# Stick-breaking attention of a two-layer encoder: product on GpSimd, factor kept in PSUM, turns of both heads together, sample moved

### What is the reference?

```python
def stick_breaking(q, k, v, q_pos, k_pos):
    z = jnp.einsum('bqhd,bkhd->bhqk', q, k) * (D_HEAD ** -0.5)
    mask = k_pos[None, :] < q_pos[:, None]
    log_stay = jnp.where(mask, jax.nn.log_sigmoid(-z), 0.0)
    csum = jnp.cumsum(log_stay, axis=-1)
    after = csum[..., -1:] - csum
    w = jnp.where(mask, jnp.exp(jax.nn.log_sigmoid(z) + after), 0.0)
    return jnp.einsum('bhqk,bkhd->bqhd', w, v)

def even_mixer(...):
    ...
    # prompt: stick_breaking in blocks of 128 queries; sample: 32 queries over 512 cached keys and its own 32
    u = jax.nn.gelu(u); vb = rms_norm(jax.nn.gelu(vb), gb); gated = spatial_gate(u, vb, ws, bs, ...)
    return jnp.concatenate([att, gated], axis=-1) @ w_out
```

### Which lines change?

`stay` in SBUF is dropped: ScalarE makes `sg` first, and then writes sigmoid(-z) over z in PSUM, one head at a time; VectorE's scan reads it there, and z's buffer is free for step `it + 2` only once step `it` is scanned. The product goes to GpSimd, both heads in one instruction. VectorE takes over the copy of head 1's turned tile, ScalarE keeps head 0's. TensorE turns both heads one after the other, and then does the value product. The sample's two steps stand between blocks 3 and 4.

```diff
+        STEPS += [(8, [0, 1, 2, 3], PAST, TS), (8, [0, 1, 2, 3], 0, PAST)]
         for b_, old in ((4, 384), (5, 384), (6, 512), (7, 512)):
             for p_ in range(4):
                 STEPS += [(b_, [p_], old, (b_ + 1) * P - old), (b_, [p_], 0, old)]
-        NP = len(STEPS)
-        STEPS += [(8, [0, 1, 2, 3], PAST, TS), (8, [0, 1, 2, 3], 0, PAST)]
         NS = len(STEPS)
+        ORDER = [0, 1, 2, 3, 8, 4, 5, 6, 7]
...
                 if it < NS:
                     if it >= 2:
-                        pe.wait_ge(a_sg, it - 1)
+                        pe.wait_ge(a_sc, SCANS[it - 2])
...
                 if 0 <= it - 3 < NS:
-                    pe_w_turns(pe, it - 3, 0)
+                    for e in range(2):
+                        pe_w_turns(pe, it - 3, e)
                 if 0 <= it - 4 < NS:
                     pe_w_v(pe, it - 4)
-                if 0 <= it - 3 < NS:
-                    pe_w_turns(pe, it - 3, 1)
...
             for it in range(NS + 6):
+                if 0 <= it - 3 < NS:
+                    dst, src = w_out(dve, it - 3, 1)
+                    dve.tensor_copy(dst, src).then_inc(a_pt[1], 1)
...
-                    dve.wait_ge(a_st, it + 1)
                     if kept_free(it):
-                        dve.wait_ge(a_w, 2 * kept_free(it))
+                        dve.wait_ge(a_w, kept_free(it))
                     if not newest(it):
                         dve.wait_ge(a_sc, SCANS[it - 1])
                     for e in range(2):
+                        dve.wait_ge(a_st, 2 * it + e + 1)
                         for c in range(0, columns(it), w):
                             at_e = x[:, e, c0 + c:c0 + c + w]
-                            dve.tensor_tensor_scan(at_e[:, ::-1], stay[it % 2][:, e, c:c + w][:, ::-1],
+                            dve.tensor_tensor_scan(at_e[:, ::-1], zps(it)[:, e, c:c + w][:, ::-1],
...
-                    n = columns(it)
-                    dve.wait_ge(a_sg, it + 1)
-                    for e in range(2):
-                        dve.wait_ge(a_sc, SCANS[it] - (n // w if e == 0 and b < 8 else 1 if e == 0 else 0))
-                        sge = sg[it % 5][:, e, 0:n]
-                        dve.tensor_tensor(sge, sge, x[:, e, c0 + 1:c0 + 1 + n], ALU.mult).then_inc(a_w, 1)
...
-                    if it >= 2:
-                        act.wait_ge(a_sc, SCANS[it - 2])
-                    act.activation(stay[it % 2][:, :, 0:n], z, ACT.Sigmoid, scale=-1.0).then_inc(a_st, 1)
                     act.activation(sg[it % 5][:, :, 0:n], z, ACT.Sigmoid).then_inc(a_sg, 1)
+                    act.wait_ge(a_sg, it + 1)
+                    for e in range(2):
+                        act.activation(z[:, e, :], z[:, e, :], ACT.Sigmoid, scale=-1.0).then_inc(a_st, 1)
                 if 0 <= it - 3 < NS:
-                    for e in range(2):
-                        dst, src = w_out(act, it - 3, e)
-                        act.activation(dst, src, ACT.Copy).then_inc(a_pt[e], 1)
+                    dst, src = w_out(act, it - 3, 0)
+                    act.activation(dst, src, ACT.Copy).then_inc(a_pt[0], 1)
+
+        def pool_stick(pool):
+            for s in range(NS):
+                n = columns(s)
+                x, c0 = kept_at(s)
+                w = sg[s % 5][:, :, 0:n]
+                pool.wait_ge(a_sc, SCANS[s])
+                pool.tensor_tensor(w, w, x[:, :, c0 + 1:c0 + 1 + n], ALU.mult).then_inc(a_w, 1)
```

More of the change, by code:

```diff
@@ L131, in build_encoder @@
         kept = [at(f"kept{i}", o_h + 18432 + 8224 * i, [P, 2, 2 * QC + 3]) for i in range(2)]
-        stay = [at(f"stay{i}", o_h + 36864 + 4096 * i, [P, 2, QC]) for i in range(2)]
         wT = [at("wT0", o_z + 20 * ZB, [P, 2, QC]), at("wT1", o_e + 13952, [P, 2, QC])]
@@ L843, in build_encoder @@
         a_tn, a_pt = [sem("a_tn0"), sem("a_tn1")], [sem("a_pt_act"), sem("a_pt_dve")]
-        a_pv, a_o, att_a = sem("a_pv"), sem("a_o"), sem("att_a")
+        a_pv, a_o = sem("a_pv"), sem("a_o")
         def zps(s):
@@ L889, in pe_stick @@
                     if it >= 2:
-                        pe.wait_ge(a_sg, it - 1)
-                    if it < NP:
+                        pe.wait_ge(a_sc, SCANS[it - 2])
+                    if STEPS[it][0] < 8:
                         pe_z(pe, it)
@@ L944, in pe_w_turns @@
             n = columns(s)
-            pe.wait_ge(a_w, 2 * s + e + 1)
+            pe.wait_ge(a_w, s + 1)
             if s >= 1:
@@ L957, in pe_w_v @@
             pe.wait_ge(a_pt[1], s + 1)
-            if b >= 2 and ps[0] == 0 and newest(s):
-                pe.wait_ge(a_o, b - 1)
+            q = ORDER.index(b)
+            if q >= 2 and ps[0] == 0 and newest(s):
+                pe.wait_ge(a_o, q - 1)
             for n, p in enumerate(ps):
@@ L971, in pe_w_v @@
                         m = P if b < 8 else TS
-                        mm = pe.matmul(PS[64 * e:64 * e + 64, 6 + b % 2, p * m:(p + 1) * m], v, x,
+                        mm = pe.matmul(PS[64 * e:64 * e + 64, 6 + q % 2, p * m:(p + 1) * m], v, x,
                                        start=(newest(s) and kt == 0 and (b < 8 or p == 0)),
@@ L995, in dve_stick @@
             for it in range(NS + 6):
+                if 0 <= it - 3 < NS:
+                    dst, src = w_out(dve, it - 3, 1)
+                    dve.tensor_copy(dst, src).then_inc(a_pt[1], 1)
                 s = it - 5
-                if 0 <= s < NS and (s + 1 == NS or STEPS[s + 1][0] > STEPS[s][0]):
+                if 0 <= s < NS and (s + 1 == NS or STEPS[s + 1][0] != STEPS[s][0]):
                     b = STEPS[s][0]
@@ L1001, in dve_stick @@
                     dve.tensor_copy(Z[:, EQ:EQ + 4, c0:c0 + m],
-                                    PS[:, 6 + b % 2, 0:4 * m].rearrange("p (k q) -> p k q", k=4))\
-                       .then_inc(a_o if b < 8 else att_a, 1)
+                                    PS[:, 6 + ORDER.index(b) % 2, 0:4 * m].rearrange("p (k q) -> p k q", k=4))\
+                       .then_inc(a_o, 1)
                 if it < NS:
@@ L1807, in _ @@
                 split(u)
+            pool_stick(pool)
             for u in range(U_EOUT + 2, U_F0):
@@ L1834, in _ @@
             act.wait_ge(out_k, 32)
-            act_mix(act, 1, [0, 1, 2, 3, 12, 13, 14, 15], att_a, 1, out_v, 32)
+            act_mix(act, 1, [0, 1, 2, 3, 12, 13, 14, 15], a_o, 9, out_v, 32)
             act_pre_ffn(act, 1)
@@ L1905, in _ @@
             pe_stick(pe)
-            pe.wait_ge(att_a, 1)
+            pe.wait_ge(a_o, 9)
             pe_outproj(pe, U_EOUT, J_EOUT, 1)
```

### What does the profiler show before the change?

One profiled execution on the slowest core, in us unless ns is written; L12 is line 12 of the kernel. 1 busy time (PEld: TensorE's weight loads), 2 busy tenths in 40 slices (PEclk: granted clock), 3 DMA queues, 4 the chain that ended last, 5 costly groups with the idle time before them and its releaser, 6 DMA issues.

```text
span 2646.6 us, 38780 instructions
## 1 busy us (share of the span) xinstructions
PE 2557.3 (97%) x16477; PEld 2411.1 (91%) x16477; DVE 1220.0 (46%) x1624; ACT 610.5 (23%) x889; POOL 1006.8 (38%) x854
## 2 busy tenths in 40 slices
PE   6999999899999999999989999899999999999998
PEld 6998865899999999999969987569999999999998
DVE  5224399534332433333468886554433243333324
ACT  3100078321100000010238801552210000001000
POOL 4333200154333444433442333773433344443341
PEclk8999999999999999999999998999999999999999
DMA  5101120211111111111040112103111111111101
GB/s 199 48 33 34 48 98 1 83 48 33 48 48 48 48 48 33 46 48 48 21 142 17 48 49 39 15 1 114 33 48 48 48 48 48 33 46 48 48 32 66
DMA packets 96246, 134.14 MB, mean 51 GB/s; under 512 B 16369, under 2 KB 81969, under 8 KB 95634
## 3 DMA queue, kind: packets, MB, share of 16 engines
q1 hardware_dynamic: 92466, 114.35, 13.7%
q10 hardware_dynamic: 3680, 18.36, 1.7%
HBM read 113.16 MB, written 18.73 MB: 50 GB/s over the span
## 4 chain that ended last, share of the span: by engine, by line
PE 84%; DVE 7%; ACT 5%; issue 3%; DMA 0%; another core or an unknown queue 0%; SPq 0%; POOL 0%; DVEq 0%; ACTq 0%
PE PS L246 76%; ACT reach L1310 4%; DVE kept L1015 2%; PE PS L1261 2%; PE PS L1290 2%; PE PS L1230 1%; DVE sg L1024 1%; DMA xtok<-in_x_prompt 0%; DVE score L1396 0%; DVE h L425 0%; DVE diag L434 0%; PE PS L622 0%; PE PS L1146 0%; PE PS L1130 0%; DVE rstd L395 0%
## 5 line engine op out<-in xcount | busy, mean ns | idle before, releaser
L1788 POOL TENSOR_TENSOR w_sp<-stage,ones 128x512 fp32r<-128x512 f32 x372 | 385.2, 1068 | 1521.5 <-PE PS L246 1471.3
L246 PE MATMUL PS<-h,w_sp 128*128 128x352 f32 (+1 forms) x5256 | 871.7, 325 | 27.3 <-POOL w_sp L1792 14.2
L246 PEld LDWEIGHTS PS<-h,w_sp 128*128 128x128 f32 (+1 forms) x5256 | 854.6, 189 | 34.8 <-issue 15.8
L246 PE MATMUL PS<-hid,w_sp 128*128 128x352 f32 x4608 | 749.0, 323 | 0.0
L246 PEld LDWEIGHTS PS<-hid,w_sp 128*128 128x128 f32 x4608 | 744.7, 188 | 0.0
L246 PE MATMUL PS<-hz,w_sp 128*128 128x352 f32 x3456 | 567.7, 323 | 0.0
L246 PEld LDWEIGHTS PS<-hz,w_sp 128*128 128x128 f32 x3456 | 558.6, 188 | 0.0
L1792 POOL TENSOR_TENSOR w_sp<-stage,w_sp 128x512 fp32r<-128x512 f32 x372 | 526.2, 1449 | 0.0
L337 DVE TENSOR_TENSOR xT<-PS,xT 128x1056 f32<-128x1056 f32 x248 | 311.5, 1256 | 345.2 <-PE PS L246 345.2
L303 ACT ACTIVATE rbuf<-rbuf 128x1056 f32<-128x1056 f32 x64 | 69.7, 1088 | 1234.2 <-DVE rbuf L327 1234.2
L327 DVE SCALAR_TENSOR_TENSOR rbuf<-PS,rstd 128x1056 f32<-128x1056 f32 x64 | 80.5, 1257 | 505.4 <-PE PS L246 505.3
(11 more groups left out here) (264 smaller groups left out, 1578.4 us busy)
## 6 DMA issues: line engine op xcount, KB each, us to landing
stage<-in_w_ffn SPq DMA_DIRECT2D x64, 1024.0 KB, 5.1
stage<-in_w_in_even SPq DMA_DIRECT2D x9, 1024.0 KB, 5.0
stage<-in_w_in_odd SPq DMA_DIRECT2D x9, 1024.0 KB, 4.8
x_spill<-xT ACTq DMA_DIRECT2D x2, 4224.0 KB, 13.8
xT<-x_spill ACTq DMA_DIRECT2D x2, 4224.0 KB, 13.1
xtok<-in_x_prompt SPq DMA_DIRECT2D x8, 512.0 KB, 8.0
stage<-in_w_out_even SPq DMA_DIRECT2D x4, 1024.0 KB, 8.9
stage<-in_w_out_odd SPq DMA_DIRECT2D x4, 1024.0 KB, 4.7
```

What stands on the lines that cost most here:

```text
L246: mm = pe.matmul(out[0:m, c, :], lhs, rhs(k, b)[:, c * CH:(c + 1) * CH], start=(i == 0 and n == 0), stop=(i == nk - 1 and n == 2))
L1788: pool.tensor_tensor(w_sp[:, s, 0, q:q + 512], stage[:, s, q:q + 512], ones[:, 0:1].to_broadcast([P, 512]), ALU.mult).then_inc(w_hi_done, 1)
```

### How long did it take before?

| | |
|---|---|
| Time, median of 3 runs | 2649.55 us (2648.91 to 2650.23) |
| The profiled execution | 2648.54 us, span 2646.6 us |
| Granted clock, mean | 0.985 |
| PE busy, whole span | 2557.3 us (97%) |
| DVE, ACT, POOL busy | 1220.0, 610.5, 1006.8 us |
| 440 to 460 us: PE, PEld busy | 19.54, 12.03 us |
| 440 to 460 us: DVE, ACT, POOL busy | 20.00, 16.11, 0.00 us |

### What happened to the run time?

The kernel needs nearly the same time, 0.27% less.

The changed kernel takes 2643.69 us, median of 9 runs (2640.28 to 2647.88), against 2650.77 us (2648.91 to 2651.51) for the kernel before in the same runs. The ratio is 0.9973, with a 95% interval of 0.9964 to 0.9982: 0.27% faster. The profiled execution took 2644.87 us, with a span of 2643.1 us.

What follows compares the result with a forecast made beforehand. VectorE was taken to bound the attention, then TensorE: about 3 us gained there, 2 to 3 us from the sample, 2 us given back by GpSimd's last product and z's buffer; sum 4 us, forecast 2645.5 us, range 2638 to 2653.

Steps and rivals of the forecast that it cites:

- the bound passes from VectorE to TensorE: Attention: with the product off VectorE, TensorE becomes the limit after a few per cent, about 3 us gained.
- The price put on VectorE's step: Attention: VectorE loses the 1.33 us product, gains a 0.68 us copy, and comes to about 2.95 us a step.
- a pair of steps needs 6.8 us of TensorE: Attention's long steps: 3.56 us with new keys, about 3.27 with old, so 6.8 us a pair against 7.0 before.
- the sum: TensorE's pieces added per step, 3.56 or 3.27 us; over the whole change, all terms added to 4 us gained.
- GpSimd's 2.9 us: Attention: GpSimd's product for both heads takes about 2.9 us, twice 1449 ns, and stays below 3.4.
- GpSimd might become the limit beside a busy VectorE: Long attention steps: GpSimd's product takes 3.8 us or more, kernel about 2661 us; chance of slower 0.20.
- The sample: End of attention: its small steps no longer stand last, where TensorE waited for ScalarE's copies; gives 2 to 3 us.
- the forecast of 4 us less: Whole kernel: predicted 2645.5 us; chances 0.42 faster by over 0.2%, 0.38 within 0.2%, 0.20 slower.

Runs made afterwards that it cites:

- both fillings: Changed kernel plus 17 needless turns before the third step's z and 20 more ahead of the output projection; 2629.14 us, ratio 0.9921.

### Why was the prediction right on side and size, and which of its terms were not?

**The main cause.** The change made the kernel 0.27% faster (2643.69 against 2650.77 us) because two parts of it work together in the long steps of the attention. The product went from VectorE to GpSimd, which took 1.33 us a step off the engine that set the pace (a copy of 0.68 us came on), and TensorE, nearly as full, got a shorter step from turning both heads one right after the other. The 31 steps of blocks 4 to 7 went from 91.45 to 85.19 us, the whole attention from 146.5 to 138.6 us. With VectorE relieved but the two turns on either side of the value product, those steps took 90.61 us and the kernel 2653.16 us (0.13% slower than before). With the turns in one row but the product still on VectorE they took 91.03 us, and the kernel 2648.14 us (0.07% less, an interval that reaches no difference). So nearly all of the gain in these steps needs both.

**That the bound passes from VectorE to TensorE** was right. From 440 to 462 us the chain of waits was scans, products and issue on VectorE before, and is TensorE's z, mask, turns and values after. The price put on VectorE's step was too low: 2.95 us follows neither from the 3.5 us that a step took, less 1.33 and plus 0.68 (2.85), nor from two scans and a copy (3.1). Measured, VectorE is busy for 21.10 of 22.00 us after the change, 96%, about 3.1 us a step. It would set the limit again after a few per cent.

**That a pair of steps needs 6.8 us of TensorE** was the term that failed. I had taken TensorE's pieces from the kernel before, with each turn at 0.6 us, and so gave the new order of the turns no value. A pair of block 7 takes 6.45 us: 3.35 us for the step with new keys, where the sum was 3.56, and 3.10 us for the one with old keys, where it was 3.27. TensorE goes from one kind of work to another (scores, turns, values) once less in a step, and that is worth about 0.2 us. The steps then gained 6.3 us where the sum had 3. The other half of that part I did not see at all: with the turns apart, VectorE, which copies head 1's tile before it scans, waits 21.4 us for turns in place of 6.6 us, and a pair takes 7.19 us, more than the sum of TensorE's pieces.

**GpSimd's 2.9 us** was mis-sized: it measured 2.18 us for 1024 elements, and the 2.9 came from a row of the weight splitting that takes 1449 ns for 512. Nothing hung on it, as either is below TensorE's step. The Trainium skill, GPSIMD Engine Reference, section Elementwise — side-by-side cycle accounting, states about 2.6 cycles an element, at 1.2 GHz; the estimate from that page is 1024 x 2.6 / 1.2 = 2.22 us, and the trace agrees with 2.18.

**That GpSimd might become the limit beside a busy VectorE**, the strongest way to the slower side, did not happen, and the real danger was the reverse. With the factor sigmoid(-z) in SBUF, and otherwise the changed kernel with the waits that go with it, GpSimd kept its 2.2 us, the 512-element scans went from 1.2 to 1.9 us, and the kernel took 2679.64 us, 36 us more than the changed one. In the kernel before, with the factor in SBUF too but GpSimd idle beside the scans, they took 1.2 us. What makes the move to GpSimd possible is thus the factor in PSUM, which leaves the scan one large input less in SBUF.

**The sample** (its two small steps moved from the end to the middle) was sized right in the attention, 2 to 3 us expected and 2.0 us found when it is put last again, but it buys no time that can be measured: that kernel took 2640.91 us, a ratio of 0.9965 against 0.9973, with intervals that overlap.

**What the sum lacked** is the clock behind the attention. TensorE waits 3.33 us for the projection's first tile, and the granted clock is then 0.50, the lower level of 1.2 GHz, for the next 6 us; before it waited 2.93 us there and the clock stayed at 1.00. The stretch to the second layer's indexer became 2.7 us longer. With 20 needless turns in that wait the clock stayed at 1.00 and the stretch was 2.1 us shorter. The Trainium skill, TensorE: Matmul & The Clock Gate, Part 1, states that the clock of the array is halved after idleness and comes back with activity, and these traces agree. The 0.4 us by which the wait grew is not shown to be what tipped it: with the factor in SBUF the clock stayed at 1.00 after a wait of 3.34 us, and with the sample last it was 0.50 for 3.4 us after one of 2.93. The fill, where the third z waits 2.80 us and the clock falls too, costs little: with the wait filled, the attention was 1.1 us shorter, and equally long whether the clock there was 0.79 or 1.00.

That the forecast of 4 us less met 7.1 us less on the right side is in part luck. Its terms had errors of opposite sign: the steps gained about 3 us more than the sum had, the other parts of the attention about 1 us more, and the clock, which it had not, took 2.7 back, while its own terms added up to 3 to 4. That makes about 5 us; the other 2 of the measured 7.1 were found in no stage.

### What carries over to other kernels?

Where two engines are within a few per cent of each other, price the second one under the new order too, and not only the work that is taken off the first: here relief alone gained 0.8 us in the long steps and reordering alone 0.4, both together 6.3. Before giving GpSimd a product that runs beside VectorE's scans, look at where the scans' inputs lie: with one of them in PSUM a scan cost 1.2 us, with both in SBUF 1.9 us. After a change to a stage, look also at the granted clock of the stage behind it: here it fell to 0.50 for 6 us behind an almost unchanged wait and took back 2.7 us.

### What did the runs show of the hardware?

- A 512-element VectorE scan with both inputs in SBUF that starts 0.30 us after a GpSimd product took 2.96 us, and ended 1.09 us after the product; the GpSimd products did not slow (2.21 us on average, against 2.18 with the factor in PSUM).
- ScalarE writes sigmoid over its own PSUM input in 0.58 us for 512 elements, the same as into SBUF (0.60 us).
- Plain 128x128 turns can hold TensorE's granted clock at 1.00 through a wait: 20 of them did before the projection, where 3.33 us of idleness had been followed by 0.50. With 17 of them in another wait the clock was 1.00 in one profile and 0.79 in another.
- The same wait was not always followed by the same clock. Before the projection, 3.33 us was followed by 0.50 for 6 us, and 3.34 us in another kernel by 1.00; 2.93 us was followed by 1.00 in one kernel, and by 0.50 for 3.4 us in another.
- The runs of the changed kernel spread over 7.6 us, those of the kernel before over 2.6 us beside them and over 7.25 us in a larger set of 23, and the times of the changed kernel go with the mean granted clock: 0.980 in the two slowest (2647.88 and 2645.88 us) and 0.983 in the four fastest (2640.28 to 2641.75 us).
- Twenty needless instructions ahead of the first projection took about 9 us off the second layer's attention, more than 1100 us later, where a stall of TensorE near 1647 to 1656 us was gone. The kernel before, the changed one and the other variants all took 148.2 to 150.4 us there, and only the one with both fillings 139.9. The cause is open.
